# Products of the identity with itself in five waits of TensorE, in a hybrid attention and mixture-of-experts layer

**Profiler page.** The page is one execution under the profiler, slowest core; times in us unless marked ns, Lnnn a source line. Parts: engine busy times, 40 slices in busy tenths (PEclk is TensorE's granted clock), DMA queues, the critical chain, the costliest instruction groups (busy, mean ns, idle before and its releaser), DMA issues.

```text
span 936.1 us, 13843 instructions
## 1 busy us (share of the span) xinstructions
PE 878.7 (94%) x5283; PEld 469.3 (50%) x5283; DVE 405.2 (43%) x743; ACT 255.8 (27%) x529; POOL 46.8 (5%) x71
## 2 busy tenths in 40 slices
PE   3999999799999999859999999999999999999996
PEld 2445546555666545445455445544554455445533
DVE  2117444666777613463334433443344334433435
ACT  4034222566666435321110111011101110111002
POOL 2102011000000001130000000000000000000002
PEclk9999999999999999959999999999999999999999
DMA  9986423400000270168999999999999999999982
GB/s 329 384 310 208 151 70 111 179 2 1 1 1 1 91 270 1 47 223 299 355 396 389 396 397 393 390 397 397 391 392 397 397 389 395 397 395 388 397 322 91
DMA packets 104585, 246.68 MB, mean 264 GB/s; under 512 B 5844, under 2 KB 6044, under 8 KB 104552
## 3 DMA queue, kind: packets, MB, share of 16 engines
q1 hardware_dynamic: 103712, 244.36, 69.5%
q0 software_dynamic: 528, 1.28, 0.5%
q10 hardware_dynamic: 312, 0.60, 0.2%
HBM read 244.13 MB, written 2.10 MB: 263 GB/s over the span
## 4 chain that ended last, share of the span: by engine, by line
PE 90%; DVE 4%; ACT 3%; issue 2%; DMA 1%; POOL 0%; SPq 0%; ACTq 0%; DVEq 0%
PE PS L825 24%; PE PS L881 12%; PE PS L801 9%; PE PS L596 6%; PE PS L737 6%; PE PS L511 5%; PE PS L689 4%; PE PS L813 4%; PE PS L814 3%; PE PS L673 3%; PE PS L461 2%; PE PS L654 2%; ACT Pb L1062 2%; PE PS L675 1%; PE PS L655 1%
## 5 line engine op out<-in xcount | busy, mean ns | idle before, releaser
L825 PE MATMUL PS<-slot,xT 128*64 128x512 f32 x1024 | 226.2, 594 | 0.1
L825 PEld LDWEIGHTS PS<-slot,xT 128*64 128x64 f32 x1024 | 72.0, 137 | 142.2 <-issue 142.2
L1515 DVE TENSOR_TENSOR acc<-PS,acc 128x512 f32<-128x512 f32 x128 | 79.3, 682 | 99.6 <-PE PS L814 99.6
L881 PE MATMUL PS<-slot,hidT 128*64 128x512 f32 x512 | 113.4, 595 | 0.8 <-DVE hidT L1525 0.8
L1132 ACT ACTIVATE xT<-PS,modcol 128x128 f32<-128x128 f32 x64 | 24.0, 455 | 260.5 <-PE PS L801 260.5
L801 PE MATMUL PS<-M,xparts 128*128 128x128 bf16 x1536 | 93.0, 222 | 1.5 <-DVE M L1489 1.5
L801 PEld LDWEIGHTS PS<-M,xparts 128*128 128x128 bf16 x1536 | 89.1, 99 | 5.8 <-issue 5.6
L881 PEld LDWEIGHTS PS<-slot,hidT 128*64 128x64 f32 x512 | 35.3, 137 | 66.5 <-issue 64.0
L1530 DVE TENSOR_TENSOR yL<-PS,yH 128x512 fp32r<-128x512 f32 x32 | 22.1, 691 | 102.2 <-ACT yH L1145 100.5
L596 PE MATMUL PS<-win,hT 128*128 128x512 f32 (+1 forms) x160 | 57.7, 511 | 0.0
L1062 ACT ACTIVATE Pb<-PS,nm 128x768 f32<-128x768 f32 (+2 forms) x64 | 52.3, 818 | 19.4 <-DVE nm L1362 18.7
(11 more groups left out here) (217 smaller groups left out, 966.3 us busy)
## 6 DMA issues: line engine op xcount, KB each, us to landing
slot<-in_w_gate SPq DMA_DIRECT2D x128, 512.0 KB, 11.3
slot<-in_w_up SPq DMA_DIRECT2D x128, 512.0 KB, 11.5
slot<-in_w_down SPq DMA_DIRECT2D x64, 1024.0 KB, 11.9
mslot<-in_w_mod SPq DMA_DIRECT2D x12, 2048.0 KB, 10.0
win<-in_w_in SPq DMA_DIRECT2D x8, 768.0 KB, 15.7
wout<-in_w_out SPq DMA_DIRECT2D x1, 4096.0 KB, 12.8
xin<-in_x SPq DMA_DIRECT2D x2, 1024.0 KB, 6.5
x<-in_x SPq DMA_DIRECT2D x1, 2048.0 KB, 7.8
```

The lines of the kernel that those rows point to most:

```text
L825: last = mm(PS[CAP * e:CAP * (e + 1), 3 + m, :], xT[:, k, CAP * e:CAP * (e + 1)], slot[j][:, e, k % 4, :], start=(k == 0), stop=(k == KD - 1))
L881: last = mm(PS[CAP * e:CAP * (e + 1), 6 + n, :], hidT[:, f, CAP * e:CAP * (e + 1)], down_slot(4 + f // 2)[:, e, f % 2, n * 512:(n + 1) * 512],
L1515: tt(a, PS[:, (5, 6, 7, 0, 1, 5, 6, 7)[s], :], a, ALU.add).then_inc(acc_added, 1)
```

**Old kernel.**

- time, median of 3 runs: 935.52 us (934.99 to 936.28)
- time of the profiled execution: 937.87 us, span 936.1 us
- busy in the span: PE 94%, PEld 50%, DVE 43%, ACT 27%, POOL 5%
- chain of waits, by engine: PE 90%, DVE 4%, ACT 3%, issue 2%, DMA 1%
- PE's longest waits: L452 on the staged rows 8.5 us; L785 on the mask 7.5; L492 on x normalised 7.3; L748 on x updated 4.2; L801 on M 1.5; L758 on h2T 0.9
- granted clock, 20 to 30 us: 1.00; PE busy 0.30, 0.99, 0.07 and 0.93 us in the four stretches of 1 us from 26 us on
- granted clock, 30 to 36 us: 0.64, 0.50, 0.50, 0.65, 1.00, 1.00 in stretches of 1 us
- granted clock, 396 to 423 us: 1.00 to 398 us, 0.73 in 398 to 400, 0.50 from 400 to 419, 0.80 in 419 to 420, 1.00 behind
- chain, transposes of x: 16 in 3.67 us from 16.09 us; the next 16 in 1.90 us from 21.76 us
- DMA in the expert loop: 388 to 398 GB/s in the slices of 23.4 us

**Computes.**

```python
mod_x = (silu_c @ w_mod[l] + b_mod[l])[:, None, :]            # w_mod: 1024 x 6144
sh1, sc1, g1, sh2, sc2, g2 = jnp.split(mod_x, 6, axis=-1)
hx = rms_norm(x, attn_pre_norm[l]) * (1 + sc1) + sh1
hc = rms_norm(ctx, attn_pre_norm[l]) * (1 + csc1) + csh1
ox, oc = token_mixing(hx, hc, w_in[l], ...)                   # projections, two attentions, @ w_out
x = x + g1 * rms_norm(ox, attn_post_norm[l])
hx = rms_norm(x, ffn_pre_norm[l]) * (1 + sc2) + sh2
fx = hierarchical_moe(hx, ...)                                # top group of 4, top 2 of its 8 experts
x = x + g2 * rms_norm(fx, ffn_post_norm[l])
```

**Modification.** TensorE gets a helper that multiplies the identity (128x128, float32) by itself, `count` times, into a bank of PSUM that is written anew before it is read again. It is called with 4 ahead of the wait for the staged rows, with 25 ahead of the first transposes of x, with 22 after the logits of the last tile but one, with 6 between the last tile's transposes and its logits, and with 30 between those logits and the wait for the mask. The wait for the constants moves ahead of the first call.

```diff
--- before.py
+++ after.py
@@ -447,8 +447,14 @@
         def _(pe):
             mm, tr = nc.tensor.matmul, nc.tensor.transpose
 
+            def keep_busy(bank, count):
+
+                for _ in range(count):
+                    mm(PS[:, bank, 0:P], ident, ident, start=True, stop=True)
+
+            pe.wait_ge(cst_in, 32)
+            keep_busy(5, 4)
             pe.wait_ge(stage_in, 96)
-            pe.wait_ge(cst_in, 32)
             tr(PS[:, 7, 0:40], stage[:, :], ident[0:40, 0:40]).then_inc(cols_done, 1)
 
             def mod_chunk(i):
@@ -511,6 +517,7 @@
                 return mm(PS[:, 3 * t + n, :], hT[:, k, t * P:(t + 1) * P], win[:, k, 512 * n:512 * n + 512],
                           start=(k == 0), stop=(k == KD - 1))
 
+            keep_busy(5, 25)
             x_transposes(range(0, KD // 2))
             pe.wait_ge(spad_ready, 2)
             pe.wait_ge(bmod_in, 16)
@@ -775,8 +782,11 @@
                     logits(ti - 2)
                 out_project(ti, 1)
             logits(NT - 2)
+            keep_busy(3, 22)
             h2_transposes(NT - 1)
+            keep_busy(3, 6)
             logits(NT - 1)
+            keep_busy(3, 30)
 
 
             pe.wait_ge(mask_ready, 1)
```

**Forecast.** TensorE was taken to bound the kernel (90% of the chain of waits). Front -0.9 us and back -3.6 us made -4.5 us, less 1.2 us for a clock dip: 932.0 us, between 929.8 and 934.4 us.

**Outcome.** The kernel needs nearly the same time, 0.22% less.

| | before | after |
|---|---|---|
| median, 20 runs each | 936.38 us (934.99 to 938.43) | 934.40 us (931.56 to 937.12) |
| ratio, 95% interval | | 0.9978 (0.997 to 0.9986) |
| profiled execution | 937.87 us, span 936.1 | 933.13 us, span 931.3 |
| mean granted clock, profiled execution | 0.983 | 0.996 |

The kernel is 0.22% faster, about 2 us. The profiled executions differ by 4.7 us, and the median by less than half of that. So two things have to be told apart: what the products do when nothing disturbs them, and what differs between executions.

A forecast was written before the change was run, and what follows sets the result against it.

The forecast's parts named there:

- The sum: Whole kernel: front -0.9 us and back -3.6 us, all reaching the end, -4.5 us.
- The allowance: Two short gaps ahead of the gather (0.4 and 1.5 us): 1.2 us taken off for a possible clock dip costing 1.7 us.
- That the products raise the clock: Behind the filled waits: instructions run at about 0.117 us instead of 0.23 us; first 16 transposes 1.9 us instead of 3.67.
- The rival: Front and back waits: products themselves lack the high clock, overrun both by 5 to 6 us, about 943 us; slower 0.04.
- The four products ahead of the staged rows: Front, first wait: eight instructions at the low pace end near 9.5 us, +1.0 us, handed on by ScalarE's squares.
- 22 and 6 products overrunning the two waits around the last tile's transposes: Back: 22 overrun by 0.9 us, paid back by transposes at 1.0 us instead of 1.97; six overrun by 0.5 us.
- What the faster logits are worth: Back, last tile: logits take 1.9 us instead of 3.6, bringing the back to -1.3 us so far.
- the 30 products: Back, wait after the last logits: thirty products, 7.0 us, fit the 7.45 us wait.
- Positions: Back, ahead of the gather: the positions save 0.2 us.
- The gather: Back, ahead of the experts: at 56 ns it takes 5.4 us instead of 7.5, -2.1 us.

The follow-up runs named there:

- the front part alone: The whole change without its 22, 6 and 30 products, leaving the 4 and 25; 935.27 us, ratio 0.9988 to the kernel before.
- the back part alone with its waits filled: The whole change without its 4 and 25 products, 36 for 30 ahead of the mask, 6 more ahead of the gather; 934.60 us, ratio 0.9984 to before.

**Why the prediction was wrong in size.**

The prediction said 932.0 us: 4.5 us gained where nothing disturbs the products, less 1.2 us for a clock that may fall ahead of the gather. Measured: 936.38 to 934.40 us, 2.0 us. That products in the waits raise the clock for what follows was right. Two steps failed in size. The sum: undisturbed, the change gained 3.5 us and not 4.5, mostly because the routing mask could not follow the faster logits and the first four products cost more. The allowance: falls of the clock cost the median 1.5 us more than before and not 1.2. Two more differences concern the time alone: the forecast started from 935.52 us, the median of three runs, where 20 have 936.38, and 4.5 less 1.2 from there is 932.2, not 932.0.

**Main cause.** The change leaves TensorE idle for 1.54 us between the positions and the gather of the first experts' rows, just behind a wait of 1.49 us ahead of the positions. In part of the executions the granted clock falls there to half, the 1.2 GHz level, and the gather runs slowly again. Three kernels with the same products there, which differ only in the front, had gathers of 5.52, 6.77 and 8.25 us in their profiles, and gained 2.9, 1.7 and 0.2 us between the last logits but one and the first expert product. With nothing but six more products in that wait, the kernel took 931.57 us (ratio to before 0.9955, 0.9943 to 0.9967), against 934.40 us for the change (0.9978, 0.997 to 0.9986). The fastest execution is the same with and without them (931.46 and 931.56 us), so they add nothing where the clock holds; they keep it from falling. Not all of the 2.8 us between the two medians is theirs, since falls elsewhere differ from one execution to the next. But of the 11 executions of the two kernels that fill this wait none took more than 934.3 us, and of the change's 20 eleven did, up to 937.1 us. How many of the 20 fell ahead of the gather cannot be counted from one profile.

**That the products raise the clock: right.** 25 products ran ahead of the first transposes of x, and the 16 transposes behind them took 1.97 us instead of 3.67. Behind the back products the last tile's logits took 1.9 us instead of 3.6 and the gather, undisturbed, 5.52 instead of 7.51. The rival, products that never get the high clock, did not occur. Its 943 us did not follow from its own terms either: two overruns of 5 to 6 us on 935.5 us give about 946 us.

**The four products ahead of the staged rows: right sign, too small.** They were to cost 1.0 us, leaving 0.9 us of gain in front. The transpose of the staged rows began at 9.8 us instead of 8.5, and ScalarE handed on 1.25 us to the transposes of x. With 1.7 us gained by these and 0.15 us from the first w_mod product, 0.6 us was left in front instead of 0.9. With the front part alone the kernel took 935.27 us (ratio to before 0.9988, 0.9979 to 0.9996).

**22 and 6 products overrunning the two waits around the last tile's transposes: right.** 22 filled 4.99 us where the wait had been 4.18, which the faster transposes paid (0.89 us in place of 1.98 on the chain of waits).

**What the faster logits are worth: the term that was mis-sized.** The sum had 1.3 us up to the end of the logits and let the mask follow at once. Counted from the last logits but one, they ended 1.7 us sooner, but the positions, which wait for the mask, began only 0.9 us sooner. VectorE was not free. Its timeline before, and then after (rest_tmp is the cut of x for the gather, lg the sum of the logits with their bias):

```profile
403.95 1.23 DVE L1411 TENSOR_TENSOR rest_tmp<-xn,xparts 128x1024 f32<-128x1024 f32 x1 [2.06 <-ACT xparts L1116]
405.68 0.74 DVE L1419 SCALAR_TENSOR_TENSOR lg<-PS,rstd,rbias 128x36 f32<-128x36 f32 x4 [0.50 <-PE PS L758]
```

```profile
401.83 1.23 DVE L1421 TENSOR_TENSOR rest_tmp<-xn,xparts 128x1024 f32<-128x1024 f32 x1 [2.06 <-ACT xparts L1126]
402.97 0.74 DVE L1429 SCALAR_TENSOR_TENSOR lg<-PS,rstd,rbias 128x36 f32<-128x36 f32 x4
```

Before, VectorE was idle for 0.50 us ahead of lg and waited for TensorE. After, it had no idle time there: the logits were ready at 402.09 us, and lg came behind rest_tmp, at 402.97. rest_tmp waits for ScalarE, whose work for it begins when the last tile's transposes end, and these, counted in the same way, ended only 0.3 us sooner. Of the 1.7 us, 0.8 were turned into idle time of TensorE. This is also why the 30 products left 1.49 us of the wait for the mask open and not 0.4.

**Positions.** 0.2 us were expected and 0.05 came (0.57 to 0.52 us for ten and four short instructions, of 32 columns).

**The gather.** 2.1 us expected, 2.0 measured where the clock stayed up. With all this the back is 2.9 us instead of 3.6, and front and back 3.5 us instead of 4.5 in an undisturbed execution. The fastest of the 20 executions of each kernel agree: 935.0 us before and 931.6 after.

**The allowance of 1.2 us: right place, too small.** The two gaps ahead of the gather were seen, and likened rightly to the half-idle stretch from 26 to 29 us behind which the clock fell for 3.4 us. One fall was priced at 1.7 us, and the first gap was taken for 0.4 us where 1.49 was measured. In one execution the half clock held from 410 to behind 416 us and took nearly all 2.9 us of the back. The median after lies 2.8 us above the fastest execution, the median before 1.4 us: 1.5 us more are lost to falls than before. Other falls, at 30 us (1.7 us) and near 177 us in attention (1.2 us), both behind short waits of TensorE, were in some profiles and not in others. The one profile of before had both, and its execution took 1.5 us more than the median.

That the place where the clock changes differs from run to run is also what the Trainium skill tells of its rise at the start of work, in "TensorE: Matmul & The Clock Gate", Part 1: The HAM clock gate. The traces agree: the same 50 product instructions in front took 6.39, 6.59, 7.08, 7.74 and 7.75 us in the profiles of the five kernels that have them.

**What stays open.** In how many executions each of the three places has its fall. What the four products ahead of the staged rows give for their 1.25 us: no kernel left them out alone. And the 1.63 us for which TensorE stood in the last pair of experts, in the profile of the back part alone with its waits filled: the kernel differs only by products over 500 us earlier, and no semaphore was waited for. The Trainium skill, "Runtime: NRT & Kernel Launch", Instruction fetch mechanics, names a stall of the instruction fetch behind a taken branch to a page that is not loaded; whether this is one was not tried.

**What to carry to other kernels.**

Products that fill a wait are worth what runs behind them at the higher clock, not the wait. Cover the waits up to that work, the last and short one first: with two of 1.5 us left open nearly the whole gain of 2.9 us was lost in one execution, and filling the last of them was enough. Then ask who takes over the result: VectorE had waited only 0.5 us for the logits, so 1.7 us there became 0.9 us at the next step. Where the clock falls by execution, one profile is a draw; read the granted clock of every timed execution beside its time before a difference of profiles is believed.

**What the runs showed of the hardware.**

- The clock fell behind stretches that were only partly idle. Before, PE was busy 0.30, 0.99, 0.07 and 0.93 us in four successive stretches of 1 us, and the clock went to half 1 us later. In two other profiles the same part of the program was followed by no fall (0.28, 1.00, 0.01 and 0.99 us from 27 us on in one of them). In all three profiles without this fall the low pace at the start of the kernel had lasted about 1.1 us longer than in the kernel before or the change; what ties the two is not shown.
- The granted clock reads 1.00 from the start of the trace, yet the first 16 transposes took 3.67 us, where the next 16 took 1.90: at the start the pace of the instructions has to be read, not the column.
- One of the eight kernels had a standstill of TensorE of 1.63 us in the last pair of experts, 500 us behind its added products; the others had none there. Its cause is not known.
